# A causal decoder trunk on one core: the masks of an attention step's three units added together, behind all of the step's score passes

**Trace summary.** How to read it: one execution, slowest core, us unless ns; L and a number is a source line. 1 busy time by engine, 2 the same in 40 slices (tenths; PEclk the granted TensorE clock), 3 DMA queues, 4 the chain that set the end, 5 groups by cost and what they waited for, 6 DMA issues and landing times.

```text
span 781.5 us, 11568 instructions
## 1 busy us (share of the span) xinstructions
PE 749.3 (96%) x4124; PEld 581.4 (74%) x4124; DVE 537.2 (69%) x711; ACT 456.5 (58%) x665; POOL 178.5 (23%) x185
## 2 busy tenths in 40 slices
PE   4999999999999999999999969999999999999994
PEld 3978789777788889888788854677777777777763
DVE  5445378588782446632464389699988988999986
ACT  4455663487884245532442253578878778778852
POOL 3800023000000101000000110245554444555322
PEclk9999999999999999999999989999999999999997
DMA  9934521000405434532103768999999999999952
GB/s 298 237 91 137 159 85 59 1 2 2 159 6 189 135 108 156 193 118 99 55 2 108 305 236 312 395 378 380 385 371 372 378 373 379 381 383 384 335 187 107
DMA packets 61903, 164.93 MB, mean 211 GB/s; under 512 B 8706, under 2 KB 36674, under 8 KB 49576
## 3 DMA queue, kind: packets, MB, share of 16 engines
q1 hardware_dynamic: 56376, 150.69, 52.3%
q0 software_dynamic: 4480, 10.51, 6.1%
q10 hardware_dynamic: 1008, 3.21, 1.2%
HBM read 153.44 MB, written 12.85 MB: 213 GB/s over the span
## 4 chain that ended last, share of the span: by engine, by line
PE 90%; DVE 4%; ACT 2%; DMA 1%; issue 1%; POOL 0%; SPq 0%; POOLq 0%; ACTq 0%; DVEq 0%
PE ps L1980 23%; PE ps L1982 22%; PE ps L1981 22%; PE ps L2253 3%; PE ps L2201 3%; PE ps L2179 2%; PE ps L2451 2%; PE ps L2291 2%; PE ps L2182 1%; PE ps L2428 1%; PE ps L2112 1%; PE ps L2370 1%; DMA raw<-in_w_in 1%; PE ps L2183 1%; DVE wlo L1358 1%
## 5 line engine op out<-in xcount | busy, mean ns | idle before, releaser
L1358 DVE TENSOR_TENSOR wlo<-raw,whi 128x2048 fp32r<-128x2048 f32 x29 | 66.4, 2291 | 78.5 <-ACT whi L879 78.4
L1980 PE MATMUL ps<-whi,mhi 128*96 128x512 f32 (+1 forms) x276 | 109.9, 398 | 1.2 <-DVE mlo L1911 1.2
L1982 PE MATMUL ps<-whi,mlo 128*96 128x512 f32 (+1 forms) x276 | 109.0, 395 | 0.0
L1981 PE MATMUL ps<-wlo,mhi 128*96 128x512 f32 (+1 forms) x276 | 108.3, 392 | 0.0
L1373 DVE TENSOR_TENSOR wlo<-arena,whi 128x2048 fp32r<-128x2048 f32 x39 | 89.3, 2290 | 17.4 <-ACT whi L898 17.4
L741 POOL TENSOR_SCALAR stat<-stat 128x1 f32<-128x1 f32 x18 | 11.3, 630 | 353.1 <-ACT tok L904 206.7
L898 ACT ACTIVATE whi<-arena 128x2048 fp32r<-128x2048 f32 x39 | 74.7, 1915 | 26.8 <-PE ps L1982 26.8
L879 ACT ACTIVATE whi<-raw 128x2048 fp32r<-128x2048 f32 x29 | 55.4, 1910 | 48.5 <-PE ps L1982 48.4
L1980 PE MATMUL ps<-ahi,whi 128*128 128x512 f32 x192 | 75.7, 394 | 0.0
L1982 PE MATMUL ps<-ahi,wlo 128*128 128x512 f32 x192 | 74.9, 390 | 0.0
L1981 PE MATMUL ps<-alo,whi 128*128 128x512 f32 x192 | 74.9, 390 | 0.0
(11 more groups left out here) (396 smaller groups left out, 1696.2 us busy)
## 6 DMA issues: line engine op xcount, KB each, us to landing
arena<-in_exp_w_gate SPq DMA_DIRECT2D x30, 1024.0 KB, 17.6
arena<-in_exp_w_up SPq DMA_DIRECT2D x17, 1024.0 KB, 17.3
raw_a<-in_exp_w_down SPq DMA_DIRECT2D x16, 1024.0 KB, 19.7
raw<-in_exp_w_up SPq DMA_DIRECT2D x15, 1024.0 KB, 16.7
arena<-in_exp_w_down SPq DMA_DIRECT2D x9, 1024.0 KB, 21.6
raw<-in_exp_w_down SPq DMA_DIRECT2D x7, 1024.0 KB, 19.0
raw<-in_w_in SPq DMA_DIRECT2D x5, 1024.0 KB, 7.5
raw<-in_w_in SPq DMA_DIRECT2D x10, 512.0 KB, 5.6
```

Of the source, the lines that this page charges most:

```text
L1358: v.tensor_tensor(wlo[:, n % SPLIT, :], raw[:, n % RAW, :], whi[:, n % SPLIT, :].bitcast(F32), ALU.subtract).then_inc(lo_done, 1)
L1980: mm(out_, ahi_, bhi_, start=first, stop=False)
L1981: mm(out_, ahi_, blo_, start=False, stop=False)
L1982: return mm(out_, alo_, bhi_, start=False, stop=last)
```

**Starting point.**

| what | us |
|---|---|
| median of three runs | 783.63 |
| span of the profiled execution (first to last instruction) | 781.5 |
| what lies around the span (median less span) | 2.1 |
| PE busy | 749.3 (96% of the span) |
| DVE busy | 537.2 (69%) |
| ACT busy | 456.5 (58%) |
| POOL busy | 178.5 (23%) |
| attention stage, scores of step 0 to the last values of step 16 | 147 to 237 |

**Reference program.**

```
# FoX, per block of 128 queries
s = (einsum('bhqd,bhkd->bhqk', qb, k) * scale + cq[..., :, None] - cum[:, :, None, :])
p = masked_softmax(s, kpos[None, :] <= qpos[:, None])      # -1e30 where not valid
out = einsum('bhqk,bhkd->bhqd', p, v)
# NSA, branches s and w (all blocks are selected and the window spans the sequence)
s_w = einsum('bgrqd,bgkd->bgrqk', qb, kw) * scale - slopes * dist_w
p_w = masked_softmax(s_w, valid_w)
o = gb[..., 0:1] * o_c + gb[..., 1:2] * o_s + gb[..., 2:3] * o_w
```

**Change tried.** The score passes of all three units of a step are issued first. Then come the masks of the three units, four identity matmuls in a row, and each unit's last one raises `scores_done`. Since both heads of unit 2 now have their accumulation open in one bank at the same time, only the bank's first pass carries the start flag.

```
                 for e, h in enumerate(heads):
                     c0 = P * nb * e
                     out_ = bank[:, c0:c0 + P * nb]
                     if kind == "f":
-                        mm(out_, Qf[:, h, qc], Kf[:, h, 0:P * nb], start=True, stop=False)
+                        mm(out_, Qf[:, h, qc], Kf[:, h, 0:P * nb], start=(e == 0), stop=False)
                     else:
                         g = h // NSA_R
-                        mm(out_, QA[:, h, qc], KA[kind][:, g, 0:P * nb], start=True, stop=False)
+                        mm(out_, QA[:, h, qc], KA[kind][:, g, 0:P * nb], start=(e == 0), stop=False)
                         mm(out_, QB(h)[:, qc], KB[kind][:, g, 0:P * nb], start=False, stop=False)
-                    ins = mm(bank[:, c0 + P * i:c0 + P * nb], identb, maskb, start=False, stop=True)
+            for u, i, kind, heads, nb in PA.three_of(j):
+                for e in range(len(heads)):
+                    at = P * nb * e + P * i
+                    ins = mm(ps[u % 3][:, at:at + P], identb, maskb, start=False, stop=(e == len(heads) - 1))
                 ins.then_inc(PA.scores_done, 1)
```

**After the run.** Slower: a run takes 0.87% more time than it did.

The changed kernel took 791.04 us (median of five runs, 790.37 to 792.28) where the kernel before took 783.76 us (five runs, 783.25 to 785.29): a ratio of 1.0087 with a 95% interval of 1.0077 to 1.0098 (ratios, here and below, are taken over all runs of both kernels and need not be that of the two medians). It is slower, as forecast, by 7.3 us where 5.3 were forecast.

What follows compares the result with a forecast made beforehand. TensorE was taken to bound the kernel, with 90% of the chain and no idle time in the attention stage. Terms 2.5 + 1.1 + 2.0 - 0.9 + 0.6 = +5.3 us on 783.6 gave 788.9 us, range 785.5 to 793.2.

Steps and rivals of the forecast that it cites:

- The wait: Attention stage: later maxima push back VectorE's subtraction of the finished output, so TensorE's values wait in ten turns, 0.5 to 0.7 us.
- Turns 3, 4, 5, 7: Attention loop: values start 3.65 us into the step against 3.02, +0.63 each, +2.5 us.
- ScalarE's spare time stays: Attention stage: exponentials shift with the maxima, but a step grows by about as much, so ScalarE adds no loss.
- Turns 9 and 11: Attention loop: values start 4.45 us into the step against 3.88, +0.57 each, +1.1 us.
- Turns 12, 13, 14, 16: Attention loop: values start 3.45 us into the step against 2.95, +0.50 each, +2.0 us.
- The free steps: Steps 0, 1, 2, 6, 8, 10, 15, without the wait, keep the shorter score block's saving of 0.10 to 0.21: -0.9 us.
- the bank waits of the next scores have over 1 us: Attention stage: exponentials free the banks over 1 us before the next step's scores need them, so no loss there.
- The tail: Behind the last step: transposes wait for ScalarE's copies, which follow the later exponentials and maxima, +0.6 us.
- The wait is covered: Rival: the subtraction still comes before TensorE needs it, only savings of 2.6 count, 781.0 us; chance 0.06.
- The masks save nothing in a row: Rival: the gaps belong to the passes, 1.65, 2.45 and 1.53 before the masks; +8.2, 791.8 us; chance 0.10.
- No change: Rival: a longer stage is absorbed behind it, or the chip's order differs from the text: 783.6 us; chance 0.07.
- The clock falls: Rival: idle gaps in the attention stage halve TensorE's clock, ten waits of 2 us, +20, some 809; chance 0.03.

Runs made afterwards that it cites:

- e2: The changed kernel with VectorE's subtraction of the finished output moved ahead of the step's maxima: 785.31 us, ratio 1.0008 to the kernel before.
- e8: The kernel before plus one unused VectorE maximum between the maxima and the subtraction in the ten waiting turns: 791.35 us, ratio 1.0089.
- e5: The changed kernel with each unit's masks behind the next unit's passes only, not behind all three: 788.08 us, ratio 1.0035 to the kernel before.
- e4: Masks late only in steps 0, 1, 2, 6, 8, 10, 15, the others as in the kernel before: 783.83 us, ratio 0.9992.
- e6: Masks late except in steps 2, 3, 11, 12, 17; subtraction ahead of the maxima except in turns 3, 12, 17: 783.18 us, ratio 0.9979 to the kernel before.
- e1: The kernel before, unchanged, run again for a second profile: 783.8 us, span 782.0.
- e7: The changed kernel, unedited, run again for more runs and a second profile: 790.17 us, ratio 1.008 to the kernel before.

**Why the prediction was right, and where it was off.**

The forecast was slower, 788.9 us, from +5.3 us; the stage gave +5.74, and the median 791.04 lies in the range.

- **The wait: right.** Exactly the ten turns that were named wait for L1663, 0.74 us each where 0.73 was worked out for step 3; turns 6, 8, 10 and 15 don't wait. e2 (wait gone, loss gone) and e8 (wait alone, loss there) show that it is the cause.
- **Turns 3, 4, 5, 7 (+2.5): 2.76.** Turns 4, 5 and 7 came out at the +0.63 worked out, by two errors that cancel, so the match is luck. The maxima began at 1.69 and not 1.78, and the handover was underestimated: from the start of the first subtraction to the values it is 0.43 us in steps 3 and 14 of the changed kernel and in step 3 of e5 and e8, where the prediction had 0.28 plus 0.05. Turn 3 cost 0.85. Its other 0.2 us stand at the block transposes, whose weight load waits 0.38 us for ScalarE's copies (in the rows of step 3). The step that failed is the sentence that ScalarE's spare time stays: it is true of a whole step, but not of what step 3 asks of ScalarE in its middle.
- **Turns 9 and 11 (+1.1): 1.17. Turns 12, 13, 14, 16 (+2.0): 2.24.** In turn 9 the maxima came a little early (2.51 us in, not 2.57), which cancels most of the handover. In turn 14 they began 1.57 us in and the subtraction followed 1.54 later, as worked out, so the handover's 0.1 shows: the values start at 3.54 and not at 3.45. Of "VectorE is just ahead of it" only turns 3, 4, 5 and 7 had anything, by e8 0.23 us; from turn 9 on there was nothing to spare.
- **The free steps (-0.9): -1.05.** The block of step 3 fell by 0.17 and not 0.10. The masks in a row were sized about right (0.05, measured 0.06), though the row taken for their lower bound stands in a stretch at a granted clock of 0.50; the first two heads took their 0.57 and 0.46 us. The term that was off is the four passes of 128 columns: 0.40 us (166.41 to 166.81), where the upper bound of 0.48 was taken. Step 1 gained nothing, and there the sentence fails that the bank waits of the next scores have over 1 us: the first pass of step 2 waits 0.2 us for an exponential of step 1 (L2179 among the waits). Step 1's first maximum comes 2.73 us into it in both kernels, behind other work of VectorE (L1701), so that the bank comes free some 4.2 us into a step of 4.27.
- **The tail (+0.6): +0.62**, by the wait that was named. That it comes from the late maxima of the last two steps is shown by e4, which leaves both as before and loses 0.01.
- **The rivals.** *The wait is covered* is wrong: its 781.0 would need maxima by 1.05 us, and they come at 1.69. e6 shows what it takes: both lists changed, and not in every step. *The masks save nothing in a row* gave 791.8, nearest to the median, but for a wrong reason: its blocks of 1.65 us before the masks were 1.43 in step 3 (165.38 to 166.81). The Trainium skill (TensorE: Matmul & The Clock Gate, Step-by-step: what each phase is for) has weight loads pulled ahead of matmuls in flight; for four masks in a row the rows of step 3 after agree (0.06 apart, no idle time before a load), for a mask between score passes didn't. *No change* is wrong: the stretches behind the stage absorbed nothing. *The clock falls* is wrong: it stayed at 1.00 with ten gaps of 0.74 us. The profile of e2 shows such a fall once, elsewhere: TensorE waits 1.74 us for a DMA among the experts (L2431, at 541.64), and from 543.00 to 546.60 the granted clock is 0.53; none of the other nine profiles has that wait or that fall. What it hung on wasn't tried.
- **Outside the sum.** Of the 2.1 us between 788.9 and the median, 0.44 is the terms above. The rest of it stands in the first pair of medians and not in the second (5.7 us). The range held it, though it was drawn up for other unknowns; executions' own differences ahead of the stage and in the routing were no term in it. What lies around the span, taken as 2.1 us, is 1.8 and 1.9 where both are known of one execution (783.8 and 782.0 in e1, 791.1 and 789.2 in the changed kernel).

**What to carry to other kernels.**

Work that is grouped to save a fraction of a microsecond on the busiest engine also delays the signals that it raises: before moving it, follow each signal into the engine that waits for it and read what stands *behind* the waiting instruction in that engine's list, down to where the busiest engine waits for that. When the saving is real, reorder the consumer as well, and expect a next wait in the steps that ask something special of a third engine (here the block transposes); keep the change step by step where the lengths say that it pays. Compare the length of the stage in the traces beside the medians: it repeated here to 0.02 us, while medians of the same pair of kernels differed by 5.7 and by 7.3.

**What was not expected of the hardware.**

- The handover from VectorE to TensorE: the first subtraction of 128 by 128 begins 0.43 us before the values that wait for it. With 0.28 us for the subtraction (two in 0.48, overlapping by 0.08), some 0.15 us lie between its end and the first of these matmuls, five times what lies between a maximum and its exponential (0.03). In step 3 of the changed kernel some 0.12 of them pass before the weight load of that matmul begins, at 169.01:

```profile
169.01 0.34 PEld L2256 LDWEIGHTS ps<-tok,arena 128*64 128x64 f32 x6 [0.94 <-issue]
```

- The masks' weight loads had idle time before them when each stood between score passes (6.6 us in 30 times over 0.15 us), and none over 0.15 us when four stood in a row. Why the two differ was not tried.
- The routing's twelve matmuls of 512 columns took 7.03 us in one execution and 8.11 in another, in both with the granted clock at 0.50 for part of them (3.35 and 5.53 us), so the same code differs by a microsecond between executions. What decides when the clock comes back wasn't tried.
- At the start of the kernel the passes of 256 columns run at half their later pitch (0.21 us and then 0.12) for a time that differs by 2 us between executions. The granted clock reads 1.00 over the whole of it (12.00 to 17.80 us in the first profile of the changed kernel), but that is no measurement: the trace's first record of the clock stands at 17.92 us there, at 15.82 in e7 and at 15.91 and 16.49 in the two executions of the kernel before, each within 0.1 us of the change of pitch, and a time with no record counts as 1.00. So the slow passes are most likely at the 1.2 GHz level, as those of the routing are; no record shows it, and no run here was made for it.
